# A three-block network on one core: running sums kept for the next norm, one norm moved into a linear, and weight tiles multiplied in pairs

**Trace summary.** How to read it: one execution, slowest core, us unless ns; L and a number is a source line. 1 busy time by engine, 2 the same in 40 slices (tenths; PEclk the granted TensorE clock), 3 DMA queues, 4 the chain that set the end, 5 groups by cost and what they waited for, 6 DMA issues and landing times. The chain is left out here.

```text
span 4227.9 us, 51433 instructions
## 1 busy us (share of the span) xinstructions
PE 3774.1 (89%) x19109; PEld 3249.5 (77%) x19109; DVE 2514.1 (59%) x4080; ACT 1208.5 (29%) x2104; POOL 341.5 (8%) x276
## 2 busy tenths in 40 slices
PE   8998988799977987989999989999988889689998
PEld 7876764588756786689999979999857858566776
DVE  4544777554344463468999867777644437654433
ACT  1101132211021242233578843333321123403300
POOL 0000010000000020002212222222100000000000
PEclk9999988899988888999999999999989989789999
DMA  4222710222211001248889889999622111022232
GB/s 150 95 74 98 256 53 0 102 90 94 75 51 70 20 1 42 87 126 280 289 298 334 318 317 321 320 333 331 239 80 80 67 37 45 1 80 80 79 110 70
DMA packets 198961, 590.89 MB, mean 140 GB/s; under 512 B 22128, under 2 KB 80368, under 8 KB 196720
## 3 DMA queue, kind: packets, MB, share of 16 engines
q1 hardware_dynamic: 161920, 454.34, 31.5%
q0 software_dynamic: 36864, 134.23, 9.0%
HBM read 536.07 MB, written 52.43 MB: 139 GB/s over the span
## 5 line engine op out<-in xcount | busy, mean ns | idle before, releaser
L382 DVE CAST w_hi<-w_ring 128x1024 fp32r<-128x1024 f32 (+1 forms) x336 | 238.5, 710 | 585.9 <-PE banks L347 497.0
L71 DVE TENSOR_TENSOR w_lo<-w_ring,w_hi 128x1024 fp32r<-128x1024 f32 (+1 forms) x336 | 424.6, 1264 | 11.5
L2443 PE MATMUL out_ps<-w_hi,v_hi 128*128 128x384 f32 x1024 | 346.3, 338 | 45.2 <-DVE w_lo L71 45.2
L347 PE MATMUL banks<-x_hi,w_hi 128*128 128x512 f32 x896 | 356.5, 398 | 29.6 <-DVE x_lo L71 28.5
L2143 PE MATMUL up_ps<-h_hi,u_hi 128*128 128x384 f32 x1024 | 351.3, 343 | 19.7 <-DVE u_lo L71 19.6
L347 PE MATMUL banks<-x_lo,w_hi 128*128 128x512 f32 x896 | 354.4, 396 | 0.0
L347 PE MATMUL banks<-x_hi,w_lo 128*128 128x512 f32 x896 | 354.2, 395 | 0.0
L2443 PE MATMUL out_ps<-w_hi,v_lo 128*128 128x384 f32 x1024 | 344.7, 337 | 0.0
L2443 PE MATMUL out_ps<-w_lo,v_hi 128*128 128x384 f32 x1024 | 344.6, 337 | 0.0
L2143 PE MATMUL up_ps<-h_lo,u_hi 128*128 128x384 f32 x1024 | 343.9, 336 | 0.0
L2143 PE MATMUL up_ps<-h_hi,u_lo 128*128 128x384 f32 x1024 | 343.6, 336 | 0.0
(11 more groups left out here) (537 smaller groups left out, 7773.8 us busy)
## 6 DMA issues: line engine op xcount, KB each, us to landing
expert_tiles<-peer_u SPq DMA_DIRECT2D x128, 512.0 KB
expert_tiles<-peer_v SPq DMA_DIRECT2D x128, 512.0 KB
w_ring<-w_in SPq DMA_DIRECT2D x104, 512.0 KB, 4.4
w_ring<-ffn_up SPq DMA_DIRECT2D x88, 512.0 KB, 3.5
w_ring<-w_ff SPq DMA_DIRECT2D x64, 512.0 KB, 3.8
ada_ring<-w_ada SPq DMA_DIRECT2D x48, 512.0 KB, 5.6
peer_acts<-act_ring SPq DMA_DIRECT2D x128, 192.0 KB
peer_gates<-staging SPq DMA_DIRECT2D x12, 2048.0 KB
```

The lines of the kernel that those rows point to most:

```text
L71: return nc.vector.tensor_tensor(self.lo[at], value, self.hi[at].bitcast(F32), ALU.subtract)
L347: last = nc.tensor.matmul(banks[:, j, s, 0:n], a[:, u % 2, k, :], b[:, g * kg + k, x_from + c:x_from + c + n], start=(g == 0 and k == 0 an ...
L382: nc.vector.tensor_copy(w_parts.hi[:, u % 2], ring[:, u % slots]).then_inc(hi_ready, 1)
L2443: last = nc.tensor.matmul(out_ps[:, b, P:T], a[:, n % 2, b * P:b * P + P], r[:, n % 2, :], start=(n == 0 and part == 0), stop=(n == NKEYS ...
```

**Old kernel.**

| | before |
|---|---|
| median of 3 runs | 4231.55 us (4223.59 to 4234.83) |
| profiled execution, its own time | 4229.67 us |
| its span | 4227.9 us |
| mean granted TensorE clock | 0.941 of full speed |
| TensorE busy | 3774.1 us, 89% |
| VectorE busy | 2514.1 us, 59% |
| ScalarE busy | 1208.5 us, 29% |
| GpSimd busy | 341.5 us, 8% |

**Reference program.**

```python
# first block
x = layer_norm(ALPHA * x + 0.5 * swiglu(x, ffn1...), ln1_g, ln1_b)
proj = x @ w_in
o_b = silu(layer_norm(conv(u) + conv_b, conv_ln_g, conv_ln_b))
mix = concatenate([o_a, o_b], axis=-1) @ w_out
x = layer_norm(ALPHA * x + mix, ln2_g, ln2_b)
x = layer_norm(ALPHA * x + 0.5 * swiglu(x, ffn2...), ln3_g, ln3_b)
# second block
h = modulate(rms_norm(x, norm1_w), sh1, sc1)
x = x + gt1 * (hybrid_mixer(h @ w_in_2) @ w_out_2)
h2 = modulate(rms_norm(x, norm2_w), sh2, sc2)
x = rms_norm(x + gt2 * peer_apply(h2, ids, gates, peer_u, peer_v), final_norm_w)
# third block
x = x + concatenate([y_ret, y_ssd], axis=-1) @ w_out_3
x = x + square(relu(rms_norm(x, norm2_w_3) @ w_ff1)) @ w_ff2
out = rms_norm(x, final_norm_w_3)
```

**Modification.**

- Six linears that add into `x` keep a running sum over the feature blocks (`Tally`), of x or of its squares, by one or two VectorE operations behind each block. The next norm then sums one block with ones in place of eight: the mean for the three layer norms of x, the squares for three RMS norms; for these the eight squares on ScalarE go too.
- The norm of the convolution's output, a block of its own before, becomes a stage of the output projection `out1`, behind a split of the other half of its input. The weights of `out2` are fetched before the second block's mixer.
- In every linear behind a stage whose contraction is one tile (m = 1), the first two weight tiles are multiplied per block of x (`first_pair`), in place of one and then the other.
- Buffers move to make room (`p.tally` takes the place of three others; the norm's squares lie in `uv`).

```diff
+class Tally:
+    def __init__(self, p, squares, slot=0):
+        self.p, self.squares, self.total, self.scratch = p, squares, p.tally[:, slot, :], p.tally[:, 1 - slot, :]
+        ...
+        p.nc.gpsimd.memset(self.total, 0.0).then_inc(self.added, 1)
+    def take(self, dve, x, n):
+        nc = self.p.nc
+        dve.wait_ge(self.updated, n + 1)
+        dve.wait_ge(self.added, n + 1)
+        if self.squares:
+            nc.vector.tensor_tensor(self.scratch, at_block(x, n), at_block(x, n), ALU.mult).then_inc(self.squared, 1)
+            dve.wait_ge(self.squared, n + 1)
+            nc.vector.tensor_tensor(self.total, self.total, self.scratch, ALU.add).then_inc(self.added, 1)
+        else:
+            nc.vector.tensor_tensor(self.total, self.total, at_block(x, n), ALU.add).then_inc(self.added, 1)
...
     def tensor(self, pe):
         nc, kb = self.p.nc, self.kb
-        if self.center:
+        if self.center and self.tally is not None:
+            nc.tensor.matmul(self.total(0), self.p.ones, self.tally.total, start=True, stop=True).then_inc(self.mean_ready, 1)
+        elif self.center:
...
+        if self.sums_of == 1:
+            nc.tensor.matmul(self.total(0), self.p.ones, self.tally.total, start=True, stop=True).then_inc(self.sq_used, 1)
+            return
...
+            def first_pair():
+                pe.wait_ge(w_ready, 2)
+                pe.wait_ge(bank_free[0], 1)
+                pe.wait_ge(bank_free[1], 1)
+                for k in range(kg):
+                    pe.wait_ge(front[-1].lo_ready, k + 1)
+                    for u in range(2):
+                        for part, (a, b) in enumerate(w_parts.products(x)):
+                            for s, (c, n) in enumerate(halves):
+                                last = nc.tensor.matmul(
+                                    banks[:, u, s, 0:n], a[:, u, k, :], b[:, k, x_from + c:x_from + c + n],
+                                    start=(k == 0 and part == 0), stop=(k == kg - 1 and part == 2))
+                        if k == kg - 1:
+                            last.then_inc(units_done, 1)
+
             def body(i, first):
-                for u in range(units):
+                if first and m == 1:
+                    first_pair()
+                for u in range(2 if first and m == 1 else 0, units):
...
-def residual_out(p, x, gate):
+def residual_out(p, x, gate, tally=None):
...
+        ins.then_inc(tally.updated, 1)
+        tally.take(dve, x, n)
+        dve.sem_inc(bank_free[j], 1)
...
-            norm(p, mix[:, 4:8, :], mix[:, 4:8, :], 4, T, BETA_LN_EPS, cg, bias=cbeta, func=ACT.Silu)
...
-            linear(p, "out1", d["w_out1"], DB, DB, mix_parts, dve_out=residual_out(p, x, 1.0 / ALPHA),
-                   stages=lambda c2: [Split(p, c2, mix, mix_parts, DB)])
+            def split_mix(c2):
+                first = Split(p, c2, mix, mix_parts, 4)
+                return [first, Norm(p, c2, mix[:, 4:8, :], mix[:, 4:8, :], 4, T, BETA_LN_EPS, cg, bias=cbeta, func=ACT.Silu,
+                                    parts=Section(mix_parts, 4, 8), lo_ready=first.lo_ready, lo_from=4)]
+            sum2 = Tally(p, False, 1)
+            linear(p, "out1", d["w_out1"], DB, DB, mix_parts, dve_out=residual_out(p, x, 1.0 / ALPHA, sum2), stages=split_mix)
...
-            linear(p, "out2", d["w_out2"], DB, DB, mix_parts, dve_out=residual_out(p, x, gt1),
-                   stages=lambda c2: [Split(p, c2, mix, mix_parts, DB)])
+            linear(p, "out2", d["w_out2"], DB, DB, mix_parts, dve_out=residual_out(p, x, gt1, squares), before=mixed,
+                   stages=lambda c2: [Split(p, c2, mix, mix_parts.place(c2), DB)])
...
-        norm(p, x, x, DB, T, RMS_EPS, final, center=False)
+        norm(p, x, x, DB, T, RMS_EPS, final, center=False, tally=squares)
```

More of the change, by code:

```diff
@@ L75, in products, with __init__, place @@
         return (self.hi, other.hi), (self.hi, other.lo), (self.lo, other.hi)
+class Later(Parts):
+    def __init__(self, p, name, shape):
+        self.p, self.name, self.shape = p, name, shape
+    def place(self, ctx):
+        Parts.__init__(self, self.p, ctx, self.name, self.shape)
+        return self
+class Section(Parts):
+    def __init__(self, parts, a, b):
+        self.hi, self.lo = parts.hi[:, a:b, :], parts.lo[:, a:b, :]
+class Tally:
+    def __init__(self, p, squares, slot=0):
+        self.p, self.squares, self.total, self.scratch = p, squares, p.tally[:, slot, :], p.tally[:, 1 - slot, :]
+        self.updated, self.added = p.sems(None, "updated", "added")
+        if squares:
+            (self.squared,) = p.sems(None, "squared")
+        p.nc.gpsimd.memset(self.total, 0.0).then_inc(self.added, 1)
[9 more added lines that the diff above has]
+            nc.vector.tensor_tensor(self.total, self.total, at_block(x, n), ALU.add).then_inc(self.added, 1)
 class Split:
@@ L110, in __init__ @@
     def __init__(self, p, ctx, src, dst, kb, width, eps, gain, bias=None, center=True, func=ACT.Identity,
-                 parts=None, first=0, after=None, squares=None, rstd=None, root_in_bank=False):
+                 parts=None, first=0, after=None, squares=None, rstd=None, root_in_bank=False, tally=None, lo_ready=None, lo_from=0):
         self.p, self.src, self.kb, self.width, self.eps = p, src, kb, width, eps
@@ L114, in __init__ @@
         self.parts, self.first, self.after = parts, first, after
+        self.tally, self.lo_from = tally, lo_from
+        self.sums_of = 1 if tally is not None and not center else kb
         halves = 1 if width <= 512 else 2
@@ L125, in __init__ @@
             self.rstd = p.sb(ctx, "rstd", [P, width])[:] if rstd is None else rstd
[L126 to L129, removed]
+        self.eps_set, self.rms_ready, self.rstd_ready, self.scaled, self.sq_used = p.sems(
+            ctx, "eps_set", "rms_ready", "rstd_ready", "scaled", "sq_used")
+        if self.sums_of == kb:
+            (self.sq_ready,) = p.sems(ctx, "sq_ready")
+        if center:
+            self.mean_ready, self.centered = p.sems(ctx, "mean_ready", "centered")
+        if bias is not None:
+            (self.done,) = p.sems(ctx, "done")
+        if parts is not None:
+            (self.hi_ready,) = p.sems(ctx, "hi_ready")
+            (self.lo_ready,) = p.sems(ctx, "lo_ready") if lo_ready is None else (lo_ready,)
     def out(self, k):
@@ L163, in scalar @@
         nc, kb, center = self.p.nc, self.kb, self.center
-        for k in range(kb):
+        for k in range(kb if self.sums_of == kb else 0):
             if center:
@@ L173, in scalar @@
         act.wait_ge(self.eps_set, 1)
-        act.wait_ge(self.sq_used, kb)
+        act.wait_ge(self.sq_used, self.sums_of)
         nc.scalar.activation(self.halved(self.rstd), self.total(1 if center else 0), ACT.Sqrt, bias=self.eps_col[:],
@@ L203, in vector @@
                 if self.dst is None and k >= self.slots:
-                    dve.wait_ge(self.lo_ready, k - self.slots + 1)
+                    dve.wait_ge(self.lo_ready, self.lo_from + k - self.slots + 1)
                 nc.vector.scalar_tensor_tensor(out=self.out(k), in0=x[:, k, :], scalar=self.gain[:, k:k + 1],
@@ L426, in copy_out @@
     return out
-def residual_out(p, x, gate):
+def residual_out(p, x, gate, tally=None):
     def out(dve, i, j, n, psum, bank_free):
         g = gate if isinstance(gate, float) else gate[:, bass.ds(n, 1)]
-        return p.nc.vector.scalar_tensor_tensor(out=at_block(x, n), in0=psum, scalar=g, in1=at_block(x, n),
-                                                op0=ALU.mult, op1=ALU.add)
+        ins = p.nc.vector.scalar_tensor_tensor(out=at_block(x, n), in0=psum, scalar=g, in1=at_block(x, n),
+                                               op0=ALU.mult, op1=ALU.add)
+        if tally is None:
+            return ins
+        ins.then_inc(tally.updated, 1)
+        tally.take(dve, x, n)
+        dve.sem_inc(bank_free[j], 1)
     return out
@@ L547, in first_block, with ffn @@
         hg, cb, cg, cbeta, lb0, lb1 = (cols[:, 48 + 4 * i:52 + 4 * i] for i in range(6))
-        def ffn(w1, w2, prepare, fetch_x=None):
+        def ffn(w1, w2, prepare, tally, fetch_x=None):
             with ExitStack() as c:
@@ L560, in up, with layer_norm @@
                         swiglu_up(p, w1, x_parts, hidden, lambda c3, room: prepare(c3, x_parts, room), also)
-                linear(p, "down", w2, FF1 // P, DB, hidden, dve_out=residual_out(p, x, 0.5 / ALPHA), before=up)
-        def layer_norm(c, g, b, parts, **room):
-            return [Norm(p, c, x, x, DB, T, BETA_LN_EPS / ALPHA ** 2, g, b, parts=parts, **room)]
+                linear(p, "down", w2, FF1 // P, DB, hidden, dve_out=residual_out(p, x, 0.5 / ALPHA, tally), before=up)
+        def layer_norm(c, g, b, parts, tally, **room):
+            return [Norm(p, c, x, x, DB, T, BETA_LN_EPS / ALPHA ** 2, g, b, parts=parts, tally=tally, **room)]
         def fetch_x():
@@ L573, in split_inputs @@
             return [Split(p, c, x, x_parts, DB, arrived)]
```

(58 more changed lines are left out.)

**Outcome.** Run time stayed within half a per cent, up by 0.18%.

| | before | after |
|---|---|---|
| median in the comparison, 12 runs each | 4230.95 us (4220.39 to 4234.83) | 4234.43 us (4225.75 to 4241.2) |
| ratio after / before | | 1.0018, 95% interval 1.0009 to 1.0026 |
| span of the profiled execution | 4227.9 us | 4236.2 us |
| TensorE busy | 3774.1 us | 3745.9 us |
| VectorE busy | 2514.1 us | 2561.9 us |

The change makes the kernel slightly slower: by 0.18%, or 7.6 us, going by the ratio, whose interval leaves out 1. The ratio is not the quotient of the two medians; these lie 3.5 us (0.08%) apart. Work fell on TensorE (28 us less busy), and the time did not follow.

What follows compares the result with a forecast made beforehand. TensorE is busy 89% of the span, so gains come only where it waits, at norms ahead of a linear. Means -2, final -5, other squares -1, convolution -8, pairs +8: about -8 us, so 4223 us, range 4200 to 4241.

Steps and rivals of the forecast that it cites:

- running sums ahead of three layer norms: Mean sums: input projection nothing, behind second output projection 1.5 us, before second block about 2.5; less additions, -2 us.
- final norm: Kept sum of squares saves some 6.5 of 8.6 us, less 1.4 for two VectorE operations: 5 us saved.
- two other square norms: Held by weight splits; save perhaps 3.5 us, less 1.4 each for additions; counted as -1 us.
- convolution's norm inside the projection: Output projection: fetch and split hide behind the norm, half the contraction runs before it ends; about 8 us saved.
- pairs of weight tiles: Seven linears: fill VectorE's gaps but open the third tile's split behind the eviction; zero to +4 us each, about +8.
- The prediction's own path to a slower time: Each of eight pairs leaves about 4 us open, other gains hidden: 4247 us; slower given chance 0.11.

**Why the prediction was wrong.**

Forecast were 4223 us, about 8 us less than before, most likely within 0.3%. Measured were 4234 us, 3.5 us more by the medians and 0.18% (7.6 us) more by the ratio of the runs. The time lies inside the range and inside the likeliest band, but on the other side. Three of the forecast's terms missed by 4 to 10 us, all to the slower side; it is the width of the range that holds the time. Terms in us, a minus is time saved:

| term | forecast | from the traces |
|---|---|---|
| running sums ahead of three layer norms | -2 | +8: input projection +2.4, second up-projection +1.8, second block +4.1 |
| final norm | -5 | -4.6 |
| two other square norms | -1 | -1.6 |
| convolution's norm inside the projection | -8 | -3.7 |
| pairs of weight tiles | +8 | +14 |
| weights of the second output projection already there | none | -2.2 |

The convolution's and the pairs' terms are read with the help of the trace in which the pairs are undone. All add up to 10 us; the profiled spans of after and before differ by 8.3.

**The main cause is the pair of weight tiles.** With the two tiles multiplied one after the other again, and all else of the change kept, the kernel took 4222.27 us, 0.9983 of before in place of 1.0018: the pairs cost 12 to 15 us and turn a small gain into a small loss. Finishing the first tile early had a use: its buffer came free while TensorE worked for 5.4 us on the second, and the split of the third tile hid there. The pair finishes both at the end, and TensorE stands 1.6 to 4.4 us in each of nine linears, 23.0 us together: 1.6 us for the split alone, more where VectorE has other work in front of it, such as the eviction (taking a finished block out of the matmul's output). Apart from that, the first two tiles take 14.5 us less with pairs than without, since the pairs fill the gaps behind the norm; and the third tiles take 5.7 us more.

**The failed step: the size of the pairs' term, where the clock was put at nothing.** The prediction named the open split behind the eviction, with zero to 4 us in each of seven linears, and summed it to 8 us. Standing time less filled gaps is indeed 8.5 us, over nine linears. What it left out is the 5.7 us of slower third tiles, 4.9 of them in three linears where TensorE's clock fell behind the gap. In the input projection the granted clock is 0.89 of full speed from 427 to 443 us, which covers the end of the pair, the gap and the third tile, and 1.00 over the like stretch of before. The third tile took 7.4 us in three linears (input projection, first output projection, third block's first feed-forward), in place of 5.8 to 5.9 us in the linears with the short gap. With the third split moved ahead of the first eviction, pairs kept, the gaps shrink to 1.6 us, the granted clock is 1.00 there, and 6 us (medians) to 9 us (ratios, 0.9997 of before) come back. The Trainium skill (TensorE: Matmul & The Clock Gate, The HAM clock gate) says that "the default state is throttled, and activity releases the throttle"; the matmuls that went from 0.40 to 0.63 us behind a gap agree. Gap length alone does not settle it in these traces: behind 3.6 us in the second output projection the clock stayed up in the trace of after and fell in another, that of the later fetch told below.

Views of one stretch each, from and to in us, and its length: busy time (and count) of PE, PEld (TensorE's weight loads), DVE, ACT and POOL, then the granted clock (PEclk), DMA share and GB/s. Before:

```profile
389.00:418.00 29.00, 17.68 (x40) 8.56 (x41) 18.83 (x25) 12.96 (x21) 0.00 (x0) 0.84 0.60 238
424.00:440.00 16.00, 16.00 (x70) 12.85 (x69) 12.90 (x12) 1.80 (x3) 0.00 (x0) 1.00 0.54 184
```

After, the same two stretches (the norm ahead of the input projection; the pair's end and the tile behind it):

```profile
391.00:420.00 29.00, 11.45 (x19) 4.65 (x20) 15.97 (x22) 10.23 (x16) 0.00 (x0) 0.69 0.60 238
427.00:443.00 16.00, 12.16 (x46) 9.46 (x45) 9.05 (x9) 1.35 (x3) 0.00 (x0) 0.89 0.31 108
```

With the third split ahead of the first eviction, the second of them:

```profile
428.00:444.00 16.00, 13.21 (x56) 10.08 (x55) 10.62 (x10) 1.79 (x3) 0.00 (x0) 1.00 0.35 118
```

**A second failed step: the means' term had the wrong sign in two places.** It was put at nothing ahead of the input projection and at 1.5 us saved ahead of the second up-projection (the forecast says "behind the second output projection", but the norm there takes squares; the mean stands behind the first), with some 2 us taken off for all the additions. Both stages grew, by 2.4 and 1.8 us from the previous linear's last product to the first of their own. VectorE's weight splits bound the start, as the prediction said, but TensorE, with nothing to do meanwhile, came to the square sums at the lower clock (8.9 us in place of 7.1). Repeating the mean's matmul eight times, for no new result, brought them back to 7.13 us and the two linears forward by 3.3 us together, so most of the loss there is the clock; the added operation behind the last block takes 0.69 us each. The kernel's time, 4235.8 us, did not show the 3.3 us.

**A third: a transfer order was overlooked.** The prediction saved 2.5 us ahead of the second block. But the early fetch of the second output projection's weights put four weight transfers of 512 KB ahead of the ones that this block's first linear needs, and its first cast waited 9.27 us in place of 4.63: the stage took 4.1 us longer. With the fetch moved behind that linear the stage took 50.8 us in place of 55.6, while the kernel's time (4235.15 us, 0.9997 to 1.0024 of before) is too coarse to show 4.8 us. The Trainium skill (DMA: Bandwidth & Descriptors, Queues, rings and completion order) says that descriptors on one DMA engine are consumed in ring order; the cast's wait of 9.27 us agrees.

**What was right.** The final norm: 5 us forecast, 4.6 measured. The two other square norms, put at 1 us together: the query's stage took 18.8 us in place of 20.7, that of the third block's first feed-forward 17.1 in place of 16.8.

**What was half right.** The convolution norm inside the projection was put at 8 us; with the pairs undone, the stretch from the first block's mixer's last product to the end of the projection's fourth tile is 3.7 us shorter than before, so this term was twice too large: the norm starts behind two weight splits and a split of the first half, and its square sums ran at the lower clock (6.0 us in place of 3.7).

The running sums as a whole are not the main cause: without them the kernel took 4237.7 us, 1.0025 of before (1.0007 to 1.0043), no faster than with them. They do lengthen the gaps behind two pairs, since their additions stand in front of the split: without them the two output projections stand 2.2 us each, in place of 2.9 and 3.6. How much of the remaining difference belongs to each of the smaller terms stays open, since comparisons of a few us are at the edge of what the runs resolve; the rows of the traces are of one execution each.

The prediction's own path to a slower time, about 4 us open at each of eight pairs and the other gains hidden, makes 32 us by its terms and not the 16 us of its 4247 us.

**What to carry to other kernels.**

Before interleaving two units of work, ask which buffer the first one's early end was freeing, and what hid behind the second; give the follower a place (its work ahead of the eviction, or a third buffer, which no run here tried) or count the opened gap in full, clock included. Look at what stands in front of the follower on its own engine: where nothing did, the pairs came out nearly even. An early fetch is only free if nothing that is needed sooner stands behind it in the same queue. Removing work from an engine that is waiting anyway saves nothing, and on TensorE it may cost the clock of what follows, as it did ahead of two norms here.

**What the runs showed of the hardware.**

- Three of the four gaps of 2.9 to 4.4 us were followed by matmuls at the lower of the two clock levels (1.2 GHz; 0.63 us busy each, started 0.43 us apart, in place of 0.40 and 0.23): the third tile took 7.4 us. Behind the fourth, of 3.6 us in the second output projection, and behind the gaps of 1.6 us it took 5.8 to 5.9 us; behind the same 3.6 us in the trace of the later fetch it took 8.3 us.
- Seven redundant matmuls against ones, run while TensorE waited, raised the granted clock from 0.69 to 0.84 over the 29 us ahead of the input projection and shortened the way from the first weight cast to the first product from 23.05 to 21.25 us.
